# The expert slot table from one-hot matmuls instead of indirect scatters, with a finer hand-over to the expert loop

**Profile.** How to read it: one execution, slowest core, us unless ns; L and a number is a source line. 1 busy time by engine, 2 the same in 40 slices (tenths; PEclk the granted TensorE clock), 3 DMA queues, 4 the chain that set the end, 5 groups by cost and what they waited for, 6 DMA issues and landing times.

```text
span 2460.0 us, 34908 instructions
## 1 busy us (share of the span) xinstructions
PE 2268.0 (92%) x10428; PEld 1733.6 (70%) x10428; DVE 1764.7 (72%) x1956; ACT 1339.8 (54%) x1718; POOL 994.4 (40%) x614
## 2 busy tenths in 40 slices
PE   2899999788899998999499999999999999999997
PEld 2687777544466665774278788888888888888886
DVE  7314666688532334474589999999999999999997
ACT  4213534588510112220167777777777777787875
POOL 1000000277410000115646655665666655555554
PEclk9899999899999999989799999999999999999999
DMA  7021011000223334122367777798887544543343
GB/s 276 18 69 35 26 44 52 14 1 1 93 79 106 103 94 159 52 95 104 116 253 230 245 219 218 237 319 299 268 250 237 177 124 131 190 123 89 97 148 111
DMA packets 138797, 338.18 MB, mean 137 GB/s; under 512 B 30257, under 2 KB 77361, under 8 KB 115953
## 3 DMA queue, kind: packets, MB, share of 16 engines
q1 hardware_dynamic: 99872, 269.82, 30.6%
q0 software_dynamic: 38864, 67.55, 12.4%
HBM read 542.04 MB, written 77.79 MB: 252 GB/s over the span
## 4 chain that ended last, share of the span: by engine, by line
PE 72%; DVE 8%; issue 6%; ACT 6%; POOL 4%; DMA 4%; SPq 0%; DVEq 0%; POOLq 0%; ACTq 0%
PE ps L645 67%; PE ps L856 4%; ACT tmp L931 3%; POOL slot_table L1883 3%; DMA gate_up<-in_w_e_up 2%; DMA region<-in_w_ada 1%; ACT region L931 1%; PE ps L874 1%; DVE tmp L1282 1%; DVE gate_up_parts L1744 1%; DVE rows_low L1738 1%; DVE gate_parts L1532 1%; DMA region<-in_w_out 0%; DVE down_low L1725 0%; POOL keep_low L1843 0%
## 5 line engine op out<-in xcount | busy, mean ns | idle before, releaser
L645 PE MATMUL ps<-gate_up_parts,rows_high 128*128 128x512 f32 x2032 | 643.6, 398 | 15.0 <-DVE rows_low L1738 15.0
L1744 DVE TENSOR_TENSOR gate_up_parts<-gate_up,gate_up_parts 128x2048 fp32r<-128x2048 f32 x256 | 576.9, 2294 | 3.8 <-ACT gate_up_parts L1158 3.8
L1158 ACT CAST gate_up_parts<-gate_up 128x2048 fp32r<-128x2048 f32 x256 | 476.2, 1911 | 47.2 <-DMA out_rows<-region 39.0
L645 PEld LDWEIGHTS ps<-gate_up_parts,rows_high 128*128 128x128 f32 x2032 | 375.7, 190 | 91.3 <-issue 13.7
L645 PE MATMUL ps<-gate_up_parts,rows_low 128*128 128x512 f32 x1016 | 400.5, 394 | 0.0
L645 PE MATMUL ps<-region 128*128 128x512 f32 (+10 forms) x1392 | 354.6, 467 | 33.0 <-ACT region L931 14.6
L1907 POOL DMA_INDIRECT out_rows<-region,tmp x127 | 277.6, 2185 | 201.2 <-issue 84.5
L1918 POOL TENSOR_TENSOR down_low<-region,down_high 128x1024 fp32r<-128x1024 f32 x127 | 308.2, 2427 | 7.1 <-issue 3.1
L645 PEld LDWEIGHTS ps<-region 128*128 128x128 f32 (+3 forms) x1392 | 149.2, 169 | 206.1 <-issue 153.6
L1896 POOL DMA_INDIRECT region<-h_rows,tmp x128 | 137.3, 1072 | 304.9 <-PE ps L856 258.0
L1173 ACT CAST down_high<-region 128x1024 fp32r<-128x1024 f32 x254 | 253.3, 1047 | 1.0 <-DMA region<-in_w_e_down 1.0
(11 more groups left out here) (279 smaller groups left out, 3874.7 us busy)
## 6 DMA issues: line engine op xcount, KB each, us to landing
gate_up<-in_w_e_gate SPq DMA_DIRECT2D x128, 1024.0 KB
gate_up<-in_w_e_up SPq DMA_DIRECT2D x128, 1024.0 KB
region<-in_w_e_down SPq DMA_DIRECT2D x127, 1024.0 KB
region<-in_w_in SPq DMA_DIRECT2D x36, 512.0 KB, 4.2
region<-in_w_ada SPq DMA_DIRECT2D x64, 256.0 KB, 2.7
region<-in_w_ada SPq DMA_DIRECT2D x4, 2048.0 KB, 16.1
region<-in_x SPq DMA_DIRECT2D x16, 512.0 KB, 13.6
out_rows<-region SPq DMA_DIRECT2D x9, 512.0 KB, 2.6
```

The lines of the kernel that those rows point to most:

```text
L645: return pe.matmul(o, l, r, start=start, stop=stop, skip_group_check=skip)
L1158: act.copy(gu_hi[b][:, :, ks, :], e_gu[b][:, :, ks, :]).then_inc(w_hi, 1)
L1744: dve.tensor_tensor(gu_lo[b][:, :, ks, :], e_gu[b][:, :, ks, :], gu_hi[b][:, :, ks, :].bitcast(F32), ALU.subtract).then_inc(w_lo, 1)
```

**Timings so far.**

- median of 3 runs: 2465.34 us (2464.52 to 2472.68)
- the profiled execution: 2461.97 us, span 2460.0 us, mean granted clock 0.972
- PE busy: 2268.0 us (92%)
- DVE busy: 1764.7 us (72%)
- ACT busy: 1339.8 us (54%)
- POOL busy: 994.4 us (40%)
- chain that ended last: PE 72%, DVE 8%, issue 6%, ACT 6%, POOL 4%, DMA 4%

**Reference program.**

```python
CHUNK, Q_BLOCK, N_EXPERTS, TOP_K, N_GROUPS, TOPK_GROUPS = 64, 128, 64, 8, 8, 4
D_MODEL = SEQ = 1024; EXPERT_DIM = SHARED_DIM = 256; ROUTED_SCALE = 2.5; DISPATCH_BLOCK = 256

def swiglu(h, w_gate, w_up, w_down):
    return (jax.nn.silu(h @ w_gate) * (h @ w_up)) @ w_down

def routed_experts(h, w_router, router_bias, w_gate, w_up, w_down):
    ...
    _, idx = lax.top_k(jnp.where(expert_mask, choice, -jnp.inf), TOP_K)
    sel = jnp.take_along_axis(scores, idx, axis=1)
    gates = sel / jnp.sum(sel, axis=1, keepdims=True) * ROUTED_SCALE
    ...
    slot_tok = jnp.full((n_slots,), T, jnp.int32).at[dest].set(flat_tok[order])
    slot_w = jnp.zeros((n_slots,), jnp.float32).at[dest].set(flat_w[order])
    ...
    def expert_block(acc, inp):
        tok, w, e = inp
        rows = h_pad[tok]
        y = swiglu(rows, w_gate[e], w_up[e], w_down[e])
        return acc.at[tok].add((y * w[:, None].astype(y.dtype)).astype(acc.dtype)), None
    ...

def reference(...):
    ...
        # input projection, stick-breaking attention, HGRN2 recurrence, gated merge, output projection
    ...
        h2 = (rms_norm(x, norm2_g[l]) * (1 + scale2) + shift2).reshape(B * S, D)
        ffn = (swiglu(h2, w_s_gate[l], w_s_up[l], w_s_down[l])
               + routed_experts(h2, w_router[l], router_bias[l], w_e_gate[l], w_e_up[l], w_e_down[l]))
        x = x + gate2 * ffn.reshape(B, S, D)
```

**Change tried.** The table is now accumulated in one PSUM bank by 16 jobs `tb`, each of four products of 128x128 by 128x384 in one pass: the stationary side is the one-hot of a slot's row in its tile, the moving side the one-hot of the tile times token, gate high part and gate low part. For each `tb` DVE makes the one-hots (and for every second one the gates of a token block, which it made before too), ACT multiplies the two gate parts in (eight instructions of 128x128), and POOL the token (one of 128x512). Two `tb` jobs stand behind each of the last seven `sg` and `su` jobs and two behind the first pair of `sd`. The DRAM table, its padding, the 64 indirect DMAs and the read-back are gone. Further, each token block's store is issued by ACT and has a semaphore of its own, the first gathers and the splitting of the first tile's weights are placed inside the `sd` jobs, the two buffers of split weights change places, and the second tile's weights are loaded after the last `tb`. The functions of ACT's expert loop are moved ahead of its job loop unchanged.

```diff
-        gu_parts = [over(f"gate_up_parts{b}", A, 8192) for b, A in enumerate((A_HG, A_O))]
+        gu_parts = [over(f"gate_up_parts{b}", A, 8192) for b, A in enumerate((A_O, A_HG))]
...
+        gate_high = over("gate_high", A_HG + 9216 + 3 * NE, NE)
+        row_one_hot = [over(f"row_one_hot{r}", A_QK + 6144 + 512 * r, 512) for r in range(2)]
+        one_hot_values = [over(f"one_hot_values{r}", A_VI + 1536 * r, 1536) for r in range(2)]
...
+            else:
+                job("tb", 2 * n - 2)
+                job("tb", 2 * n - 1)
         for t in range(TT):
             for half in range(2):
                 job("sd", t, half)
+            if t == 0:
+                job("tb", 2 * TT - 2)
+                job("tb", 2 * TT - 1)
...
+                if b:
+                    wait_filled(sp, "tb", 2 * TT - 1)
                 load_gate_up(b, b)
                 load_down(b, b)
...
-            for t in range(TT):
-                sp.wait_ge(acc_half, 2 * t + 2)
-                sp.dma_start(out[P * t:P * t + P, :], x2[:, t, :]).then_inc(acc_out, 16)
...
+                elif kind == "tb":
+                    u = j[1]
+                    pe.wait_ge(hot_ready, u + 1)
+                    pe.wait_ge(hot_gate, u + 1)
+                    pe.wait_ge(hot_token, u + 1)
+                    for q in range(4):
+                        last = mm(ps[7][:, 0:3 * P], hot_row[u % 2][:, q, :],
+                                  hot_val[u % 2][:, q, :, :].rearrange("p v i -> p (v i)"),
+                                  u == 0 and q == 0, u == 2 * TT - 1 and q == 3, True)
...
+                elif kind == "tb":
+                    u = j[1]
+                    act.wait_ge(hot_ready, u + 1)
+                    act.wait_ge(gates_ready, 2 * (u // 2) + 2)
+                    for q in range(4):
+                        s = 4 * u + q
+                        A(hot_val[u % 2][:, q, 1, :], hot_tile[u % 2][:, q, :], ACT.Identity,
+                          scale=gate_hi[:, s:s + 1].bitcast(F32))
+                        ins = A(hot_val[u % 2][:, q, 2, :], hot_tile[u % 2][:, q, :], ACT.Identity,
+                                scale=gate_lo[:, s:s + 1])
+                    ins.then_inc(hot_gate, 1)
+                elif kind == "sd" and j[2]:
+                    t = j[1]
+                    act.wait_ge(acc_half, 2 * t + 2)
+                    act.dma_start(out[P * t:P * t + P, :], x2[:, t, :]).then_inc(acc_out[t], 16)
+                    if t == 2:
+                        wait_filled(act, "su", 1, 1)
+                        weights_hi(0, 0, False)
+                    if t == 4:
+                        act.wait_ge(tab_ready, 3)
+                        for b in range(2):
+                            gather_index(b, b, False)
...
-            act.wait_ge(acc_out, 16 * (TT + 1))
-            weights_hi(0, 0, False)
+            act.wait_ge(acc_out[2], 16)
+            move_xT(0, 0)
+            gather_index(2, 0)
             weights_hi(1, 1, False)
             down_hi(0, 0, False)
-            act.wait_ge(tab_in, 16)
-            for b in range(2):
-                gather_index(b, b, False)
-            move_xT(0, 0)
-            gather_index(2, 0)
+            act.wait_ge(acc_out[4], 16)
             silu(0, 0, False)
+            act.wait_ge(acc_out[3], 16)
             move_xT(1, 1)
             gather_index(3, 1)
+            act.wait_ge(acc_out[5], 16)
...
-                step(dve.tensor_copy(pay[:, :, 0].rearrange("p (t k) -> p t k", k=TOPK),
-                                     bc(tokid[:, :].unsqueeze(2), [P, TT, TOPK])))
                 si, lo = rsm[:, 9, :].bitcast(I32), rsm[:, 10, :].bitcast(I32)
                 step(dve.tensor_scalar(si, s8, -1.0, None, ALU.add))
-                step(dve.tensor_scalar(lo, si, P - 1, 7, ALU.bitwise_and, ALU.logical_shift_left))
+                step(dve.tensor_scalar(lo, si, P - 1, None, ALU.bitwise_and))
+                step(dve.tensor_copy(row_f, lo))
...
-                step(V(rowi.bitcast(I32), lo, si, ALU.bitwise_or))
+                step(dve.tensor_copy(tile_f, si))
+
+            def gates_of_slots(t):
 
                 wide = [P, TOPK, NE]
-                for t in range(TT):
-                    mine = s8[:, TOPK * t:TOPK * t + TOPK]
-                    if t >= 2:
-                        dve.wait_ge(pay_ready, t - 1)
-                    step(V(eqb[:, t % 2], bc(r_sl[:, t:t + 1, :], wide), bc(mine.unsqueeze(2), wide), ALU.is_equal))
-                    step(V(eqb[:, t % 2], eqb[:, t % 2], bc(r_gate[:, t:t + 1, :], wide), ALU.mult))
-                    dve.tensor_reduce(pay[:, TOPK * t:TOPK * t + TOPK, 1], eqb[:, t % 2], AX, ALU.add
-                                      ).then_inc(pay_ready, 1)
+                at = slice(TOPK * t, TOPK * t + TOPK)
+                step(V(eqb[:, 0], bc(r_sl[:, t:t + 1, :], wide), bc(s8[:, at].unsqueeze(2), wide), ALU.is_equal))
+                step(V(eqb[:, 0], eqb[:, 0], bc(r_gate[:, t:t + 1, :], wide), ALU.mult))
+                step(dve.tensor_reduce(gate8[:, at], eqb[:, 0], AX, ALU.add))
+                dve.tensor_copy(gate_hi[:, at], gate8[:, at]).then_inc(gates_ready, 1)
+                dve.wait_ge(gates_ready, 2 * t + 1)
+                V(gate_lo[:, at], gate8[:, at], gate_hi[:, at].bitcast(F32), ALU.subtract).then_inc(gates_ready, 1)
+
+            def one_hots(u):
+
+                wide = [P, 4, P]
+                at = slice(4 * u, 4 * u + 4)
+                if u == 0:
+                    dve.wait_ge(iota_ready, 1)
+                if u >= 2:
+                    wait_filled(dve, "tb", u - 2)
+                iota = bc(iota_f.unsqueeze(1), wide)
+                V(hot_row[u % 2], iota, bc(row_f[:, at].unsqueeze(2), wide), ALU.is_equal)
+                V(hot_tile[u % 2], iota, bc(tile_f[:, at].unsqueeze(2), wide), ALU.is_equal).then_inc(hot_ready, 1)
+
+            def slot_table():
+
+                wait_filled(dve, "tb", 2 * TT - 1)
+                dve.tensor_scalar(tab[:, :, 0], ps[7][:, 0:P], float(T), None, ALU.add).then_inc(tab_ready, 1)
+                dve.tensor_copy(tab[:, :, 1], ps[7][:, P:2 * P]).then_inc(tab_ready, 1)
+                dve.wait_ge(tab_ready, 2)
+                V(tab[:, :, 1], tab[:, :, 1], ps[7][:, 2 * P:3 * P], ALU.add).then_inc(tab_ready, 1)
...
+                elif kind == "tb":
+                    u = j[1]
+                    if u % 2 == 0:
+                        gates_of_slots(u // 2)
+                    one_hots(u)
+                    if u == 2 * TT - 1:
+                        slot_table()
...
+                    if half and t in (3, 4):
+                        dve.wait_ge(acc_out[t - 3], 16)
+                        dve.memset(xg[t - 3], 0.0).then_inc(xg_zero, 1)
+                    if half and t in (5, 6):
+                        weights_lo_half(0, 0, t - 5)
...
-            dve.wait_ge(acc_out, 16 * (TT + 1))
-            for b in range(2):
-                dve.memset(xg[b], 0.0).then_inc(xg_zero, 1)
-            weights_lo(0, 0)
+            rows_lo(0, 0)
             weights_lo(1, 1)
-            dve.wait_ge(tab_in, 16)
-            rows_lo(0, 0)
+            dve.wait_ge(acc_out[4], 16)
             product(0, 0, False)
             rows_lo(1, 1)
+            for t in (5, 6, 7):
+                dve.wait_ge(acc_out[t], 16)
...
-            pool.wait_ge(pad_out, 16)
-            for s in range(TT * TOPK):
-                if s % TOPK == 0:
-                    pool.wait_ge(pay_ready, s // TOPK + 1)
-                pool.indirect_dma_start(out=tab_d, out_offset=bass.IndirectOffsetOnAxis(ap=rowi[:, s:s + 1], axis=0),
-                                        in_=pay[:, s, :], in_offset=None).then_inc(scat_out, 16)
-            pool.wait_ge(scat_out, 16 * TT * TOPK)
-            pool.dma_start(tab, tab_d.rearrange("(p i) c -> p i c", p=P)).then_inc(tab_in, 16)
-            pool.wait_ge(acc_out, 16 * (TT + 1))
-            pool.wait_ge(xg_zero, 2)
```

More of the change, by code:

```diff
@@ L206, in build_program @@
         r_gate = sqx[:, :].rearrange("p (t e) -> p t e", e=NE)
-        padtab = sqx[:, 0:2 * P].rearrange("p (i c) -> p i c", c=2)
         c_col, sc_col, g1_col = (sb(n, [P, KD]) for n in ("c_col", "sc_col", "g1_col"))
@@ L229, in build_program @@
         rsm = part(A_HG + 9216, 16, NE)
-        pay, rowi = part(A_HG + 9216 + 12 * NE, NE, 2), rsm[:, 14, :].bitcast(U32)
-        s8 = rsm[:, 11, :]
+        s8, row_f, tile_f, gate8, gate_lo = (rsm[:, i, :] for i in (11, 0, 1, 2, 4))
+        gate_hi = part(0, NE, of=gate_high)
+        iota_f = part(A_W + 3584, P)
+        hot_row = [part(0, 4, P, of=m) for m in row_one_hot]
+        hot_tile = [part(A_QK + 7168 + 512 * r, 4, P) for r in range(2)]
+        hot_val = [part(0, 4, 3, P, of=m) for m in one_hot_values]
         zrow = part(A_HG + 10240, D)
@@ L242, in build_program @@
         v_d = nc.dram_tensor("values", (T, SBW), F32, kind="Internal").ap()
```

(84 more changed lines are left out.)

**After the run.** Run time went up by 2.4%.

The changed kernel takes 2525.55 us (median of 4 runs, 2523.76 to 2527.71) against 2464.93 us for the kernel before (4 runs): ratio 1.0239, 95% interval 1.0216 to 1.0262, slower by 60.6 us. The forecast was 2504 us, with a range of 2484 to 2522 us. The profiled execution has a span of 2525.9 us and a mean granted clock of 0.965 (before 2460.0 us and 0.972).

A forecast was written before the change was run, and what follows sets the result against it. PE was taken as the limit until the shared expert ends, then the slot table. Idle 42 + half-clock products 21 + jobs behind 8 + VectorE 2 - hand-over 34 = +39 us, giving 2504 us, range 2484 to 2522 us.

The forecast's parts named there:

- the price of the preparation: Before each `tb`, PE waits for DVE and ACT to finish the preceding job and prepare: 42 us idle in all.
- That PE would wait behind the preceding job, in three kinds of gap: PE idle before `tb`: four times 6.8 us behind `su`, three times 2.8 behind `sg`, 7 behind the `sd` pair.
- ACT's eight instructions at 0.2 us each: ACT's part before a `tb`: eight instructions take 1.6 us, estimated from 0.39 us for twice the size.
- POOL's token product, left out of the sum: Wait before a `tb`: only DVE and ACT preparation was counted, with no time for POOL's product.
- The half-clock products and restarts: After PE's gaps, the 64 short products run mostly at half clock, 21 us, and jobs behind lose 8 more.
- DVE's extra work among the `sd` jobs, 2 us: VectorE's extra work among the `sd` jobs adds 2 us.
- A saving of 34 us at the hand-over: Shared expert to first tile: removing POOL's scatters and preparing early saves 32 us, no half-clock first tile 2 more.
- The strongest way to the other side, 2442 us: Preparation hides behind the shared products: only 11 us of full-clock products added against 34 saved; faster had chance 0.09.
- the scatters on POOL: Before the first tile: they cause PE's wait, 31.8 us idle before the first gathered rows, and go away.

**Why the prediction had the direction right and the size too small.**

`sg`, `su` and `sd` are the jobs of the shared expert's gate, up and down products, `tb` those of the table; PE is TensorE, DVE VectorE, ACT ScalarE, POOL GpSimd.

The main cause, first. The changed kernel is 60.6 us slower (ratio 1.0239, 1.0216 to 1.0262) because TensorE, which had been unbroken through the shared expert but for 0.9 us, now waits 16 times, 52.5 us in all, for one-hots and their products with gate and token, and runs at half clock for a while behind the waits. These preparations were queued on DVE and ACT behind the job that PE had just finished. With the same work prepared one shared job earlier the idle time was 8.4 us and the kernel took 2465.57 us, 0.9978 of the kernel before (0.9960 to 0.9997). Of the 63.0 us by which the stretch from the shared expert to the first tile became shorter, 44.1 were idle time and 18.7 the same products at a higher clock. With only DVE's part prepared earlier the kernel took 2490.29 us.

The step of the prediction that failed is the price of the preparation: ACT's instructions at 0.2 us and POOL's product at nothing gave 42 us of idle time where 52.5 were measured. Two more terms were off the same way: the saving at the hand-over came out at 28.4 us instead of 34, and the half clock cost 35.2 us instead of 29. Less the 2 us that were booked for DVE and did not come from it, and less 0.9 us of a gap that is gone, these make the 19 us between the forecast and the measured stretch.

**That PE would wait behind the preceding job, in three kinds of gap.** Right. It was read off the in-order job lists. The prediction gave 6.8 us behind an `su`, 2.8 behind an `sg`, 7 behind the first `sd` pair, 42 us in all; the trace shows 7.7, 4.5 and 8.4, in all 52.5 us. This is the largest term that was mis-sized, by 10.5 us. 0.6 of that is rounding, for the three kinds add up to 42.6; and the steps listed for the wait behind an `su` add up to 6.1 us, not to the 6.3 used.

**ACT's eight instructions at 0.2 us each.** Wrong, and with POOL's product (below) the reason for most of that. The price was halved from a row of a 128x256 instruction that reads PSUM (0.39 us). The 128x128 form that reads SBUF also shows 0.39 us, and one starts every 0.29 us, so eight take 2.3 us, not 1.6. The Trainium skill's page "VectorE: DVE Perf Modes", section "The TRN2 errata — SBUF-src ops pay a fixed extra latency per instruction", gives ScalarE 224 cycles plus one per element from SBUF and 172 plus one from PSUM, at 1.2 GHz. An estimate by that figure is 0.29 us for the 128x128 form, and the trace agrees: it is the interval between starts. The second eight instructions, begun only when the first were done, make the second gap of a pair, 0.6 us behind `su` and 1.4 us behind `sg`, against about 0.5 assumed. Behind the three `sg`, where ACT alone is late, the two gaps together cost 5.0 us more than forecast, and behind the four `su` 3.5 us.

**POOL's token product, left out of the sum.** It takes 1.56 us alone and 2.46 us at its longest, which is as long as ACT's eight. With half of ACT's instructions gone the gap behind `su` stayed at 7.08 us, now ended by POOL. So ACT's length was not the only thing that held PE behind an `su`. One DVE compare beside POOL, at 1136.90, took 1.09 us instead of 0.68. The Trainium skill's page "SBUF — State Buffer", section "Who interferes with whom", says that a DVE instruction with two SBUF inputs contends with a GpSimd instruction that reads SBUF. The trace agrees in part: that compare and POOL's product beside it were longer, but three other DVE instructions with two inputs (1135.70, 1136.30 and 1138.03) kept their 0.68 to 0.69 us beside POOL, and POOL's product at 1141.54 took 1.56 us although a DVE compare of 0.69 us ran beside it.

**The half-clock products and restarts.** Right in kind: 21 us for the 64 products and 8 us for the jobs behind them were forecast. Measured are 23.7 us for the products, and 9.6 us by which the nine shared jobs up to the last `tb` grew, both together 33.3 us, and 1.9 us more behind the last `tb`; a gap of 0.9 us that the kernel before had is gone. The granted clock was 0.50 from 1138.5 to 1145.0, after a gap of 7.1 us. Behind 13 of the 16 waits four products took 1.62 us, the half-clock length; behind the first wait after each of the three `sg`, of 3.1 us, they still took 0.94 us at clock 1.00. Without gaps a pair's eight products took 1.8 us instead of 3.0.

**DVE's extra work among the `sd` jobs, 2 us.** The number was right by luck, the reason was not. The 14 `sd` jobs behind the last `tb` took 26.09 us instead of 24.24 (1168.85 to 1193.09 us in the kernel before). With the hand-over put back, and so without that extra work of DVE, they took 26.09 us too, and in both runs the granted clock was 0.50 to 0.55 for the first four microseconds. So these 1.9 us belong to the half clock, and DVE's extra work cost PE nothing there; it cost 4.1 us behind the last `sd`, as follows.

**A saving of 34 us at the hand-over.** Too high by 5.6. From the last shared product to the first tile the changed kernel takes 7.8 us instead of 36.2, so 28.4 are saved. Four of those 7.8 us are PE waiting for DVE to empty the last `sd` bank: the zeroing (twice 0.9 us) and the weight splitting (twice 2.3 us) were placed on DVE inside that stage and put it behind PE: DVE emptied that bank 4.0 us after PE's last product, and 0.7 us after it with the hand-over put back. Those 4 us were not in the forecast. The first tile started as slowly as before (its first two instructions took 1.22 us in both), so the 2 us for that were not gained either. The clock was still 1.00 through the wait of 4.1 us and at 0.50 from 1293.3, ahead of the first tile; but the second tile, behind a wait of only 1.7 us, also began at 1.22 us, so it is not shown that the first would have run faster without DVE's delay.

**The strongest way to the other side, 2442 us, if the preparation hid behind the products.** It did not come about in the kernel as changed. Prepared one job earlier it nearly did, and the kernel then took 2465.57 us beside 2470.76 us for the kernel before, 5 us less and not 23. The stretch from the shared expert to the first tile fell from 114.5 to 109.8 us, 4.6 us: 14.6 us of table products and slower jobs (eight full-clock pairs of 1.8 us are already 14, not 11), 8.4 us of gaps less the 0.9 of before, and 1.0 among the `sd` took back most of the 27.7 us saved at the hand-over.

The sum as measured, for that stretch: 52.5 idle + 33.3 for the table's products and slower jobs - 0.9 + 1.9 among the last `sd` - 28.4 at the hand-over = 58.4 us, against the forecast of 39.

Which part brought the saving is also settled: with the hand-over put back and the new table kept, the first tile started 28.6 us after the last shared product. So the early table by itself was worth about 8 us of the 36.2, and the finer hand-over 21, though the prediction named the scatters on POOL as the cause of the whole wait. Behind them stood a second chain (stores, weights split, gather) that was nearly as long. With a gather as quick as before, the 8 us would be 12, as an estimate: it was issued 12.5 us earlier, and took 9.5 us to PE instead of 4.6. How the 9.6 us of slower shared jobs divide among the gaps was not tested, and no run kept the clock up during a gap.

**What to carry to other kernels.**

In a list of jobs that every engine walks in order, helper work placed in the same slot as its consumer is exposed, behind whatever that slot's predecessor does on the helper's engine: placed one shared job ahead of its use, it left 8.4 us of idle time here instead of 52.5. Price small instructions by the interval between their starts and from the same source (SBUF or PSUM), and count every engine that feeds a wait, since the one left out may be just as late. Before crediting the removal of a long wait, ask which chain would have ended next.

**What the runs showed that had not been expected.**

- ACT instructions of 128x128 from SBUF start 0.29 us apart (0.39 us each), the length of a 128x256 from PSUM (0.38 to 0.39 us).
- POOL's tensor times scalar on 128x512 took 1.56 us alone and up to 2.46 us beside DVE; one DVE compare of 0.68 us became 1.09 us, while others beside POOL kept their length.
- Work that an engine off the path does inside a stage need not lengthen the stage: the 14 `sd` jobs took 26.09 us with DVE's 6.4 us of zeroing and splitting among them and without. It came out as 4.1 us of wait behind the stage.
- A gather of 128 rows took 4.6 us from issue to use in the kernel before, and 9.5 us while weight loads kept the DMA engines at 274 GB/s.
- The same early part of the program reached the shared expert at 1115 us in some profiles and at 1123 us in others. Behind the same wait of 2.0 us at 380 us, one ran at the full clock (the next 62 products in 5.94 us), the other mostly at half of it until 394 us (the same 62 in 9.95 us). So a single profile can be off by 8 us before the place of the change.
